# Second buffers for the SSD chunk scalars and for the norm and transpose of the per-layer embedding

**Trace summary.** The page is one execution under the profiler, slowest core; times in us unless marked ns, Lnnn a source line. Parts: engine busy times, 40 slices in busy tenths (PEclk is TensorE's granted clock), DMA queues, the critical chain, the costliest instruction groups (busy, mean ns, idle before and its releaser), DMA issues.

```text
span 11483.4 us, 134435 instructions; the slowest of 8 cores (11435.2 to 11483.4 us)
## 1 busy us (share of the span) xinstructions
PE 6382.6 (56%) x38400; PEld 3462.2 (30%) x38400; DVE 4970.2 (43%) x10761; ACT 5130.0 (45%) x9194; POOL 2226.2 (19%) x4416
## 2 busy tenths in 40 slices
PE   3666666666663566656566664555555544444444
PEld 2333333333332333333333332222222212222222
DVE  3445444444443445445445444443344423333333
ACT  3555555555553555555555554333333333333333
POOL 2323323323322323323323322000000000000000
PEclk8777777777776777777777776676676766666666
DMA  4000000000003000000000002000000020000000
GB/s 71 13 9 12 13 9 12 13 9 12 13 9 69 13 9 12 13 12 9 13 13 9 12 13 44 16 16 16 16 20 16 16 48 16 16 20 16 16 20 16
DMA packets 80614, 205.79 MB, mean 18 GB/s; under 512 B 40080, under 2 KB 40720, under 8 KB 74128
## 3 DMA queue, kind: packets, MB, share of 16 engines
q0 software_dynamic: 42016, 62.14, 3.6%
q1 hardware_dynamic: 37872, 135.05, 3.3%
HBM read 192.18 MB, written 67.11 MB: 23 GB/s over the span
## 4 chain that ended last, share of the span: by engine, by line
PE 26%; ACT 25%; DVE 22%; issue 16%; DMA 4%; POOL 2%; another core or an unknown queue 2%; DVEq 1%; ACTq 0%; POOLq 0%; SPq 0%
PE PS L94 22%; ACT L94 7%; PE PT L94 4%; ACT cacc L94 4%; DVE scrA L94 4%; DVE cacc L94 4%; ACT WB L94 3%; DMA h<-out 3%; DVE scrB L94 2%; DVE h L94 2%; POOL scrB L94 2%; ACT u_bf L94 2%; ACT stat L94 2%; DVE WB L94 2%; DVE scrC L94 2%
## 5 line engine op out<-in xcount | busy, mean ns | idle before, releaser
L94 PE MATMUL PS<-WB,uT 128*128 128x512 bf16 (+1 forms) x5632 | 1724.3, 432 | 526.4 <-DVE uT L94 294.7
L94 DVE SCALAR_TENSOR_TENSOR cacc<-xraw,LV,cacc 128x128 f32<-128x128 f32 x4608 | 1494.9, 391 | 795.8 <-ACT cacc L94 769.4
L94 ACT ACT_TABLE_LOAD x1028 | 1318.9, 1283 | 933.0 <-PE PS L94 771.8
L94 PE MATMUL PS<-uT,WB 128*128 128x128 bf16 x12288 | 1555.4, 273 | 301.9 <-ACT scrB L94 264.8
L94 PEld LDWEIGHTS PS<-uT,WB 128*128 128x128 bf16 x12288 | 1237.2, 128 | 494.1 <-issue 465.1
L94 PE MATMUL PS<-WB 128*128 128x512 bf16 (+1 forms) x3328 | 970.5, 455 | 413.4 <-DVE WB L94 190.6
L94 PE MATMUL PT<-cbf,scrC 128*128 128x128 bf16 x2048 | 358.6, 284 | 1503.0 <-ACT scrC L94 730.5
L94 PEld LDWEIGHTS PS<-WB,uT 128*128 128x128 bf16 x5632 | 592.8, 112 | 1428.4 <-issue 1164.1
L94 POOL DMA_DIRECT2D pTt<-pT x128 | 93.7, 734 | 3863.9 <-PE PS L94 3732.7
L94 PE MATMUL PS<-WB,scrC 128*128 128x512 bf16 x2048 | 767.1, 494 | 62.6 <-DVE scrC L94 62.6
L94 POOL TENSOR_TENSOR scrA<-c,sm 128x1024 f32<-128x1024 f32 x256 | 493.3, 1927 | 1406.6 <-ACT sm L94 1345.2
(11 more groups left out here) (132 smaller groups left out, 10693.0 us busy)
## 6 DMA issues: line engine op xcount, KB each, us to landing
out<-h SPq DMA_DIRECT2D x128, 512.0 KB, 2.7
h<-out SPq DMA_DIRECT2D x96, 512.0 KB, 3.9
WB<-w_in POOLq DMA_DIRECT2D x16, 1288.0 KB, 40.5
h<-x SPq DMA_DIRECT2D x32, 512.0 KB, 4.0
WB<-w_out POOLq DMA_DIRECT2D x8, 1024.0 KB, 80.3
WB<-w_g POOLq DMA_DIRECT2D x8, 1024.0 KB, 74.0
pTt<-pT POOLq DMA_DIRECT2D x128, 64.0 KB, 2.6
WB<-w_ai POOLq DMA_DIRECT2D x8, 1024.0 KB, 20.3
```

The lines of the kernel that those rows point to most:

```text
L94: return [getattr(eobj, name)(*a, **k) for name, a, k in calls]
```

**Old kernel.**

- time, median of 2 runs: 11486.31 us (11485.95 to 11486.67)
- the profiled execution: 11485.23 us; span of its slowest core 11483.4 us
- PE busy: 6382.6 us (56%)
- ACT busy: 5130.0 us (45%)
- DVE busy: 4970.2 us (43%)
- POOL busy: 2226.2 us (19%)
- ACT table loads: 1,028, 1318.9 us
- chain that ended last: PE 26%, ACT 25%, DVE 22%, issue 16%, DMA 4%
- granted PE clock, slowest core: 0.714 of full speed

**Reference program.**

```python
D_MODEL, SEQ, CHUNK, SSM_GROUPS = 1024, 4096, 128, 4
def mamba2_mixer(h, ...):
    u = rms_norm(h, norm_w)
    z, xbc, dt = jnp.split(u @ in_w, ...)
    xbc = jax.nn.silu(conv_width_4(xbc) + conv_b)
    xs, bm, cm = jnp.split(xbc, ...)
    dt = jax.nn.softplus(dt + dt_bias)
    a = -jnp.exp(a_log)
    y = ssd_chunked(xs, dt, a, bm, cm) + d_skip * xs   # the state is carried from chunk to chunk
    y = y * jax.nn.silu(z)
    y = y * lax.rsqrt(mean(y * y over each group) + EPS) * gnorm_w
    return y @ out_w

def per_layer_embedding(h, p_i, norm_w, gate_w, proj_w):
    g = jax.nn.sigmoid(rms_norm(h, norm_w) @ gate_w)
    return g * (p_i @ proj_w)

for i in range(4):
    h = h + (mamba2_mixer(h, ...) if i < 2 else swa_layer(h, k_shared, v_shared, ...))
    h = h + per_layer_embedding(h, p[i], ...)
```

**Change tried.** The chunk scalars get a second tile, smb, and chunks alternate between the two. The PLE of the SSD layers gets tiles of its own for the normed rows (ub_p) and their transpose (uT_p), uses PT slots 4 to 7, and takes PSUM banks 2, 3, 5 and 6 for its matmuls where it had 0, 1, 2 and 3. The norm at a chunk's start keeps u_bf and uT and uses PT slots 0 to 3. Both norms thereby go through the branch of norm_T that transposes four blocks, multiplies them by the norm weight, and does this twice; before, eight blocks were transposed and multiplied at once. The attention layers' code is as it was.

```diff
         sm = sb("sm", [128, 16, 32], F32)
         B_sm = Buf("sm")
+        smb = sb("smb", [128, 16, 32], F32)
+        sm2 = [sm, smb]
+        B_sm2 = [B_sm, Buf("smb")]
+        ub_p = sb("ub_p", [128, D], BF16)
+        uT_p = sb("uT_p", [128, 8, 128], BF16)
+        B_ubp, B_uTp = Buf("ub_p"), Buf("uT_p")
...
-                norm_T(hh, bh, stt, bst, 0, NW)
+                norm_T(hh, bh, stt, bst, 0, NW, alt=(u_bf[:], B_u, uT[:], B_uT, 0))
...
-                dtr, dt_, dta, acs, tmp, dte, ea, cd, ee = (sm[:, i, :] for i in range(9))
+                smx, Bsmx = sm2[c % 2], B_sm2[c % 2]
+                dtr, dt_, dta, acs, tmp, dte, ea, cd, ee = (smx[:, i, :] for i in range(9))
                 P.op("dve", lambda e: e.tensor_tensor(out=dtr, in0=PS[1][:, 0:32], in1=LV[:, DTB:DTB + 32], op=ALU.add),
-                     R=[SMB, B_LV], W=[B_sm])
+                     R=[SMB, B_LV], W=[Bsmx])
...
-                ple(hh, bh, stt, bst, pT_t[slot], B_pT[slot], PNW)
+                ple(hh, bh, stt, bst, pT_t[slot], B_pT[slot], PNW, alt=(ub_p[:], B_ubp, uT_p[:], B_uTp, 4),
+                    banks=(2, 3, 5, 6))
                 store_chunk(L, c)
```

More of the change, by code:

```diff
@@ L584, in mamba_layer @@
-                P.op("act", lambda e: e.activation(out=ee, in_=dtr, func=AF.Exp), R=[B_sm], W=[B_sm])
-                P.op("act", lambda e: e.activation(out=dt_, in_=ee, func=AF.Ln, bias=1.0), R=[B_sm], W=[B_sm])
+                     R=[SMB, B_LV], W=[Bsmx])
+                P.op("act", lambda e: e.activation(out=ee, in_=dtr, func=AF.Exp), R=[Bsmx], W=[Bsmx])
+                P.op("act", lambda e: e.activation(out=dt_, in_=ee, func=AF.Ln, bias=1.0), R=[Bsmx], W=[Bsmx])
                 P.op("dve", lambda e: e.tensor_tensor(out=dta, in0=dt_, in1=lsm[:, 0, :], op=ALU.mult),
-                     R=[B_sm, B_lsm], W=[B_sm])
+                     R=[Bsmx, B_lsm], W=[Bsmx])
@@ L588, in mamba_layer @@
                 P.op("pe", lambda e: e.matmul(PS[1][:, 32:64], lhsT=U32, rhs=dta, start=True, stop=True),
-                     R=[B_sm, B_cst], W=[SMB])
+                     R=[Bsmx, B_cst], W=[SMB])
                 P.op("pe", lambda e: e.matmul(PS[1][:, 64:96], lhsT=ones32, rhs=dta, start=True, stop=True),
-                     R=[B_sm, B_cst], W=[SMB])
-                P.op("dve", lambda e: e.tensor_copy(out=acs, in_=PS[1][:, 32:64]), R=[SMB], W=[B_sm])
+                     R=[Bsmx, B_cst], W=[SMB])
@@ L593, in mamba_layer @@
+                P.op("dve", lambda e: e.tensor_copy(out=acs, in_=PS[1][:, 32:64]), R=[SMB], W=[Bsmx])
                 P.op("dve", lambda e: e.tensor_tensor(out=tmp, in0=PS[1][:, 64:96], in1=acs, op=ALU.subtract),
[L594 to L597, removed]
+                     R=[SMB, Bsmx], W=[Bsmx])
@@ L598, in stageA @@
+                P.op("act", lambda e: e.activation(out=dte, in_=tmp, func=AF.Exp), R=[Bsmx], W=[Bsmx])
+                P.op("act", lambda e: e.activation(out=ea, in_=acs, func=AF.Exp), R=[Bsmx], W=[Bsmx])
+                P.op("act", lambda e: e.activation(out=cd, in_=PS[1][:, 64:96], func=AF.Exp), R=[SMB], W=[Bsmx])
                 def stageA(g):
@@ L647, in stageA @@
                                                           in1=dt_[:, 8 * g:8 * g + 8].unsqueeze(2).to_broadcast([128, 8, 64]),
-                                                          op=ALU.mult), R=[B_PT, B_sm], W=[Bxd])
+                                                          op=ALU.mult), R=[B_PT, Bsmx], W=[Bxd])
                     yield
@@ L657, in stageA @@
                                                           in1=dte[:, 8 * g:8 * g + 8].unsqueeze(2).to_broadcast([128, 8, 64]),
-                                                          op=ALU.mult), R=[Bxd, B_sm], W=[Bxw])
+                                                          op=ALU.mult), R=[Bxd, Bsmx], W=[Bxw])
                     yield
@@ L672, in stageB @@
                                                           in1=dta[:, 8 * g:8 * g + 8].unsqueeze(2).to_broadcast([128, 8, 128]),
-                                                          op=ALU.mult), R=[B_cst, B_sm], W=[B_A[0]])
+                                                          op=ALU.mult), R=[B_cst, Bsmx], W=[B_A[0]])
                     yield
@@ L706, in stageB @@
                                                           in1=cd[:, 8 * g:8 * g + 8].unsqueeze(2).to_broadcast([128, 8, 64]),
-                                                          op=ALU.mult), R=[B_St[g], B_sm], W=[B_St[g]])
+                                                          op=ALU.mult), R=[B_St[g], Bsmx], W=[B_St[g]])
                     yield
@@ L716, in stageB @@
                                                           in1=ea[:, 8 * g:8 * g + 8].unsqueeze(2).to_broadcast([128, 8, 64]),
-                                                          op=ALU.mult), R=[B_PS[3], B_sm], W=[B_B[0]])
+                                                          op=ALU.mult), R=[B_PS[3], Bsmx], W=[B_B[0]])
                     P.op("act", lambda e: e.activation(out=scrD[:, g * 512:(g + 1) * 512], in_=Sg, func=AF.Copy),
```

**Outcome.** The kernel needs nearly the same time, 0.29% more.

The changed kernel takes 11514.73 us (median of 12 runs, 11509.24 to 11523.49), the kernel before 11484.62 us beside it. The ratio is 1.0029, with a 95% interval of 1.002 to 1.0038: 0.3% slower, where 2.2% faster had been forecast.

A forecast was written before the change was run, and what follows sets the result against it. A chain of dependences across SSD chunk seams, with no engine full, was taken as the bound. 5.1 us earlier uT less 1 us for table loads left about 4.1 us at 62 seams, 255 us: 11230 us, range 11070 to 11420.

The forecast's parts named there:

- The next uT no longer waits for the gate matmuls: At the SSD chunk seam: the next chunk's uT multiply waits while PLE's gate matmuls read uT; the change removes that wait.
- uT comes 5.1 us earlier: At each SSD chunk seam, with halved transposes and multiplies, the next uT ends at about 3011.9 instead of 3017.03.
- The 0.6 us that the forecast set for PLE's own halved norm: Split in halves, PLE's norm at the seam ends about 0.6 us later, estimated for one more hop each way.
- What follows uT stays as long as it was: Unwritten step: the 5.1 us head start at uT, less 1 us, was counted as saved at every seam.
- One microsecond off for more table loads: 1 us a seam deducted, as the next chunk's early ScalarE norm may add to twelve table loads of 1.283 us.
- The second sm gives nothing: The second chunk-scalar tile gains nothing, since the PT order already puts all readers of sm ahead.
- The attention layers are untouched: No change in time was forecast for the attention layers; all gain was at 62 SSD seams.
- The other side of the forecast: Early norm's loads and passes lengthen the chain, matmuls eat the head start: 4.8 us lost per seam, 11780 us; over 2% slower: 0.08.
- 4.1 had been forecast: Net gain per SSD chunk seam: 5.1 us less 1 us, about 4.1 us at 62 seams, 255 us.

**Why the prediction was wrong.**

The forecast was 11230 us and the measured time 11514.73 us: 0.3% slower (ratio 1.0029, interval 1.002 to 1.0038) instead of 2.2% faster. The main cause is the order in which ScalarE now takes the end of one chunk and the start of the next. Once the per-layer embedding (PLE) had buffers and PSUM banks of its own, the scheduler was free to choose that order, and at 42 of 62 chunk borders it put PLE's first tanh ahead of the next chunk's softplus (Exp, Ln) and the second behind it. Against both tanh behind the softplus this costs 4.0 us each time: 109.71 us a chunk against 105.70 us in a kernel where both were tied behind and the same was computed. That kernel took 0.9883 of before. Both tanh ahead, as before the change, was not run with the own buffers.

Point by point:

- **The next uT no longer waits for the gate matmuls.** Right, but it was not the whole wait. On the mean of 62 borders uT was done 14.50 us behind the residual add before, and 10.93 us after. Before, the gate matmuls had ended at 11.80 us and the transposes at 11.92 us, and uT's multiply began at 13.29 us, at every border right behind PLE's first product in VectorE's queue, which waits for the tanh. The forecast did not see that wait in the queue, and the changed kernel has one of the same kind behind uT.
- **uT comes 5.1 us earlier.** Mis-sized: 3.57 us. The 0.6 us that the forecast set for PLE's own halved norm was exact (its uT ended at 5.73, then 6.31 us). What it left out is that gate matmuls, just set free, are put between the four-block transposes of the second norm, so that its second multiply waited 1.94 us for TensorE at a border of the changed kernel (3032.00 us). With both norms back to eight transposes and one multiply the next uT was done at 8.89 us, and the chunk was 2.1 us shorter in either order of ScalarE, 103.58 against 105.70 us and 107.64 against 109.71 us. In the whole time the halved transposes cost 67 us (0.9883 against 0.9825 of before).
- **What follows uT stays as long as it was.** This is the step that failed. It was not written as a term: the forecast carried the head start at uT straight to the chunk's end. From uT to the first convolution multiply it was 9.9 us before (14.50 to 24.36) and 12.6 us after (10.93 to 23.51). Before, the next chunk's dt matmuls shared bank 1, and uT its buffer, with PLE's gate; that forced both tanh to be over before the softplus began, with one load for tanh and one for Ln. Those shared buffers were also an order. Without them there are three loads of 1.28 us up to the convolution input in 42 chunks, the add that starts the next chunk's softplus stands in VectorE's queue behind a product that waits for the tanh, and the copy of the convolution input stands in ScalarE's behind the second tanh. The scheduler's durations (a constant and a rate by elements) have no table load in them, so it cannot see what the loads of an order cost. A further 2 us a chunk went behind the first convolution multiply: from there to the chunk's end it was 82.79 us before and 84.74 us after, and it was 84.5 to 84.9 us in the other kernels with own buffers too, whatever the order and the transposes, where PLE's tail was not moved into that stretch. The cause of that part stays open. The slower operations of GpSimd and VectorE told below would come to 1.6 us a chunk if all of it told (an estimate: 72 convolution multiplies by 8 ns and 4 products by 252 ns).
- **One microsecond off for more table loads.** The right kind of cost in the wrong place. The forecast looked for it in the next chunk's early norm (Square, Ln, Exp); but outside the stretch from the residual add to the convolution input both kernels have the same 643 loads in the SSD layers. The 22 loads more (1,050 against 1,028) are one more at 42 borders and one fewer at 20: they came from tanh and softplus taking turns.
- **The second sm gives nothing.** Right as far as it was tried: alone it ran at 1.0003 of before (0.9994 to 1.0013); with PLE's own buffers it was not taken away.
- **The attention layers are untouched.** Their code is, but not the order of their instructions. Behind the SSD layers the changed kernel was 44 us faster (4369.8 against 4413.5 us on core 1), while the SSD layers were 71 us slower. The difference is about the 27 us by which that core's span grew. That stretch was shorter in all three kernels with halved transposes (4369.8 to 4395.6 us) than in the four with whole ones (4413.5 to 4431.9 us); the reason was not looked into.
- **The other side of the forecast** was an early norm in the way of the group pipeline, with 2.6 us of loads and matmuls that eat the head start, 11780 us. The head start was indeed eaten, but not by that norm, and 0.3% slower is far less than that.

Without the two losses, of the order and of the halves, the gain is near the forecast: with own buffers, own banks and whole transposes a chunk took 3.57 us less than before, where 4.1 had been forecast, and the kernel took 0.9825 of before (0.9809 to 0.9842). That they are so near is in part luck: uT came 5.6 us earlier, the border had one table load where it had two (1.28 us), and about 2 us were lost behind the first convolution multiply; the forecast had neither of the last two. With PLE's tanh then tied ahead of the softplus it fell back to 1.004 (1.0025 to 1.0055). When PLE's whole tail (tanh, products, update of h) was held back behind the next chunk's first convolution, with the halved transposes, it was 0.9903 (0.9888 to 0.9918).

The Trainium skill, page "ScalarE: Activation LUTs", section "Table sets: the hidden batching unit", says that Exp and tanh have a set in common and Exp and Ln another, and to batch activations by set rather than by function. The traces agree: in the changed kernel Exp, Ln and Exp ran with no load between them at 2600.78 to 2603.39, and an Exp behind a tanh needed none at 2605.19, while tanh, Exp, Ln needed one in front of the tanh (3033.61) and one in front of the Ln (3036.80).

**What to carry to other kernels.**

A shared buffer or bank also fixes an order; before giving a stage its own, ask which order the queues of ScalarE and VectorE will then have, and read the trace for what stands in each in-order queue between the operation that was freed and the next one that sets the pace. A scheduler that does not know what a table load costs can need that order tied by hand, around functions of different table sets. And when undoing one part of a change brings back much more than that part can cost, look for an order that changed along with it, and fix the order in both variants to tell the two apart.

**What the runs showed of the hardware that was not expected.**

A change of table took about 1.37 us between two activations that follow each other: in the changed kernel an Exp ended at 3036.73 and the Ln behind the load began at 3038.10, with a load of 1.28 us between, and before it was the same from 3019.37 to 3020.74.

Operations of GpSimd and VectorE took longer where the change put them beside each other. In the second SSD layer (3757 to 7000 us of core 1) PLE's update of h took 1438 ns on the mean where it took 1225 before, the convolution multiplies 398 against 390 ns, and GpSimd's products for the segment sums 2182 against 1930 ns. Before, none of the 64 updates of h in the trace ran beside a GpSimd product, and none took over 1,227 ns; in the changed kernel 62 of 64 did, and these took 1,463 ns on the mean. At one border the update of h took 1.98 us, beside GpSimd work without a break; VectorE's row and GpSimd's rows of the changed kernel, core 1:

```profile
2608.00 1.98 DVE L94 SCALAR_TENSOR_TENSOR h<-scrA,h 128x1024 f32<-128x1024 f32 x1
```

```profile
2605.85 3.04 POOL L94 TENSOR_TENSOR St<-St,smb 128x512 f32<-128x512 f32 x3 [13.59 <-ACT smb L94]
2608.86 2.87 POOL L94 TENSOR_TENSOR scrA<-c,smb 128x1024 f32<-128x1024 f32 x1
```

That the two engines hinder each other here was read from the traces and not tried by itself.
